# Second experts: the first expert's tokens gathered alone, the others' gathering put behind its gate and up products

## The chip, the cores and the metric

The kernel runs on one core of one Trainium2 chip. The core has five engines with a queue of instructions each: TensorE (PE in the profile, with its weight loads as PEld), VectorE (DVE), ScalarE (ACT), GpSimd (POOL) and SyncE (SP), which here issues the large weight transfers. Engines wait for each other through semaphores. The metric is device time in microseconds (us) of the whole program, inputs in device memory to output in device memory; the median of several executions counts.

## The reference, cut to what matters

The program is a chain of two network blocks on 256 tokens of width 1024 in float32. The change lies in the last part of the second block, a mixture of 8 experts of which every token uses 2:

```python
def _moe(h, router, wg, wu, wd):                       # h: 256 x 1024
    probs = jax.nn.softmax((hf @ router), axis=-1)     # 8 experts
    top_p, top_i = lax.top_k(probs, 2)
    top_p = top_p / jnp.sum(top_p, -1, keepdims=True)
    gates = jnp.sum(one_hot(top_i, 8) * top_p[..., None], axis=1)
    for e in range(8):
        out = out + gates[:, e:e+1] * _swiglu(hf, wg[e], wu[e], wd[e])

def _swiglu(h, wg, wu, wd):                            # wg, wu: 1024 x 1408, wd: 1408 x 1024
    return (jax.nn.silu(h @ wg) * (h @ wu)) @ wd

h = layer_norm(alpha * h + f)                          # f: the experts' sum; the end of the program
```

## The kernel before, in words

Everything ahead of the second experts is left as it is. There the kernel computes for each expert only the tokens that chose it. A rank table orders the experts by their token counts; in the order of work (x = 0 to 7) experts x = 0, 2, 3, 4 and 5 are "wide" and get 96 token columns, x = 1, 6 and 7 get 64. The first one in the order of work is a fixed expert whose columns begin at column 0 of the sorted list.

**Gathering.** DVE builds a one-hot matrix `Gs1` (256 tokens by 512 sorted places, in two halves of 256 places; semaphore `one_hot` counts them). PE multiplies the normalized rows `xrow` with it in 8 jobs named `xm` (function `place`): job i makes two of the eight 128-row slices of one half in a PSUM bank, with four matmuls of 256 columns. ACT empties each job with two activations that also scale and shift, into `XSm`, 128 x 8 x 608: all columns of all experts. POOL then copies the 96 columns of one expert from `XSm` at an offset that it reads from a table into one of two buffers `XG2` (function `columns`, semaphore `m_xg`), one copy for each expert. `job` hands out the PSUM bank of a job (by `psum`) and waits until that bank's earlier job is emptied, `empty_all` waits until all jobs are emptied (semaphore `mm_free` counts the emptied ones, `mm_done` the finished ones).

**Products.** PE's order is the list `MORDER`: gate 0, up 0, gate 1, down 0, up 1, gate 2, down 1, up 2, and so on, at the end gate 7, up 7, down 6, down 7. Gate products write the banks P0 to P2, up products P3 to P5, down products P6 and P7. Each weight matrix comes in four quarters of 1.44 MB (down: three of 1.57 MB and one of 1.05 MB), so 96 loads in all, into a ring of 10 slots. For a wide expert PE first multiplies its 64 low columns with quarters 0 and 1, then its 32 high columns with all four quarters, then the low columns with quarters 2 and 3.

**Loads.** SP issues the 96 loads in the order of the list `MLOADS` and, from the eleventh on, waits ahead of each until PE is done with the quarter that lies in its slot (`m_used`, `m_gate`, `m_up`, `m_down`). The slots are handed on in the order in which PE uses the quarters: the loads 10 to 13, counted from 0, wait for the four quarters of gate 0, 14 to 17 for those of up 0, 18 to 21 for gate 1, 22 and 23 for the first two of down 0. The first ten loads are gate 0, up 0 and the first half of down 0.

**Around the products.** ACT makes the sigmoid of the gate product from PSUM, DVE multiplies gate, sigmoid (`m_gl`) and up product (`m_act`), and transposes the result in 32 x 32 blocks (`lay`, semaphore `m_at`); its buffer `glA` lies in the memory of `Gs1`. PE may begin gate x + 1 when DVE has read gate x (`m_gl`). ACT copies the down product out (`out_`, semaphore `m_ys`), POOL writes it to device memory. The experts x = 6 and 7 don't go that way: PE adds their rows straight to the tokens with a weighted one-hot matrix (`scatter`), which DVE builds (`Gw2`), PE turns (job `gt1`) and ACT copies.

Of the kernel before, what the change touches and what calls it, by code (L numbers as in the profile page):

```python
# [6 lines left out]
ALU = mybir.AluOpType  # L7
# [3 lines left out]
KT = D // 128  # L11
# [209 lines left out]
def build(nc, a, out, where1, where2):  # L221
    ctx = ExitStack()
    with ctx:
# [302 lines left out]
        for l in range(2):  # L526
# [4 lines left out]
            if l:  # L531
                jobs += [("rt1", 2), ("rkn1", 1), ("xm", 8), ("gt1", 1), ("last1", 1)]
            else:
                jobs += [("lbA0", 1), ("lbB0", 1)]
# [8 lines left out]
        def psum(stage, n):  # L543

            if stage in ("dt", "seg", "wo"):
                return P[n % 2]
            if stage == "rt0":
                return P[2 + n - START["rt0"]]
            if stage == "wT0":
                return P[3]  # L550
            if stage == "gt1":
                return P[7]
            if stage == "rt1":
                return P[4]
            if stage == "rkn1":
                return P[6]
            return P[2 + n % 2] if stage in PAIRED else P[n % 4]

# [285 lines left out]
        def _(pe):  # L844
# [403 lines left out]
            def m_sweep():  # L1248
# [43 lines left out]
                def down(x):  # L1292
                    aT = aTA if x < 7 else aTL
                    for s0 in (0, 2):
# [18 lines left out]
                        for part in parts:  # L1313
                            for s in (s0, s0 + 1):
                                last = part(s)
                                if part is parts[-1]:
                                    used(last, x, "down", s)
                        if x == 7 and s0 == 0:
                            pe.wait_ge(S("m_ys"), ys_done(7))
                            pe.wait_ge(S("m_act"), 8)  # L1320
                            scatter(0, ys64)

                for x, kind in MORDER:
                    if kind == "gate":
                        pe.wait_ge(S("m_xg"), x + 1)
                        wait(pe, "m_gl", x)
                        gate_or_up(x, kind)
                    elif kind == "up":
                        wait(pe, "m_act", x)
                        gate_or_up(x, kind)  # L1330
                        if x == 0:
                            pe.wait_ge(S("one_hot"), 4)
                            b = job("gt1", 0)
                            for j in range(2):
                                for c in range(2):
                                    at = 256 * j + 128 * c
                                    last = turn(b[:, at:at + 128], Gw2[j][:, c, :])
                            done(last)
                    else:
                        pe.wait_ge(S("m_at"), x + 1)  # L1340
                        if x:
                            pe.wait_ge(S("m_ys"), ys_done(x))
                        else:
                            pe.wait_ge(S("mm_free"), START["gt1"] + 1)
                        down(x)
                pe.wait_ge(S("m_ys"), ys_done(8))
# [266 lines left out]
            for l in range(2):  # L1613
# [268 lines left out]
                if l:  # L1882
                    router(1, 8)
                    keep(P[7], 8)
                    pe.wait_ge(S("turn_free"), 24 + 8)
                    for i in range(8):
                        place(job("xm", i), i // 4 + 1, i % 4, xrow, Gs1)
                empty_all()
                if l:
# [41 lines left out]
        def _(dve):  # L1931
# [521 lines left out]
            def m_sweep():  # L2453

                dve.wait_ge(S("pool_set"), 6)
                dve.wait_ge(S("mm_done"), START["xm"] + 8)
                for j in range(2):
                    for c in range(2):
                        ins = ts(Gw2[j][:, c, :].rearrange("p (r s) -> p r s", s=CAP64),
                                 iota2[:, 0:CAP64].unsqueeze(1).to_broadcast([128, 2, CAP64]),  # L2460
                                 kw2[j][:, c:c + 1], kw2[j][:, 2 + c:3 + c], ALU.is_equal, ALU.mult)
                        if c:
                            mark(ins, "one_hot")
                        else:
                            V(ins)

                def gate(x):
# [20 lines left out]
                def lay(x):  # L2488
# [12 lines left out]
                    else:  # L2501
                        ins.then_inc(S("m_at"), 1)

                for x in range(8):
                    gate(x)
                    up(x)
                    lay(x)
                    if x == 2:
                        dve.wait_ge(S("router"), 16 * 9)
# [386 lines left out]
        def _(act_):  # L2896
# [278 lines left out]
            def m_sweep():  # L3175
# [16 lines left out]
                for x in range(8):  # L3192
                    gate(x)
                    if x:
                        out_(x - 1)
                    else:
                        n, b = ready("gt1")
                        fn(GT2[0], b[:, 0:N], ACT.Copy)
                        F(n, fn(GT2[1], b[:, N:2 * N], ACT.Copy))
                out_(7)  # L3200

            def m_general():
# [36 lines left out]
            for l in range(2):  # L3239
# [100 lines left out]
                if l:  # L3340
# [18 lines left out]
                    router(1, 8)  # L3359
                    for i in range(8):  # L3360
                        n, b = ready("xm", i)
                        p, q = i % 4, i // 4
                        for kk in range(2):
                            k = 2 * p + kk
                            ins = fn(XSm[:, k, 256 * q:256 * q + 256], b[:, 256 * kk:256 * kk + 256], ACT.Identity,
                                     scale=gsp[:, k:k + 1], bias=bsp[:, k:k + 1])
                            if kk:
                                F(n, ins)
                            else:
                                A(ins)  # L3370
                else:
                    table(ACT.Ln)
# [17 lines left out]
        def _(pool):  # L3390
# [163 lines left out]
            def m_sweep():  # L3554
# [5 lines left out]
                pool.wait_ge(S("cnt_ready"), 2)  # L3560
                pool.wait_ge(S("mm_free"), START["xm"] + 4)
                columns(0)
                pool.wait_ge(S("mm_free"), START["xm"] + 8)
# [146 lines left out]
```

## Time and profile before

| What | Value |
|---|---|
| median of 3 runs | 2724.64 us (2715.22 to 2725.04) |
| the profiled execution | 2721.12 us, its span 2719.5 us |
| PE busy | 2535.1 us, 93% of the span |
| DVE, ACT, POOL busy | 33%, 20%, 14% |
| the stretch of the gathering and the second experts | 2358 to 2706 us of the span |

All durations below are of the one profiled execution; times of day are us from the start of its span. The 3.5 us between its own time and the median are within the spread of the runs. Of the page, the second part is read first here: in the last seven slices of the span (68 us each), the transfers run at 240, 342, 423, 424, 423 and 301 GB/s after four slices at 63 to 135. So the stretch of the second experts is one in which both PE and the transfers are close to full, and how they hang together has to be read from the trace in time order.

### The profile page before, as it was taken

How to read it: one execution, taken by the hardware profiler on the slowest of the kernel's cores; microseconds unless marked ns; L12 is line 12 of the kernel's file. 1: busy time of each engine (PE TensorE's matmuls, PEld its weight loads, DVE VectorE, ACT ScalarE, POOL GpSimd, SP SyncE). 2: the span in 40 equal slices, each digit the busy share in tenths (PEclk: the TensorE clock that was granted, in tenths of full speed). 3: DMA queues.
4: the chain of work that ended last, by engine and by line, in shares of the span. 5: the costliest groups of instructions: out<-in, count | busy, mean ns of one | idle time of the engine just before them, and what ended most of it. 6: DMA issues, size and time to landing. Idle time of an engine off the chain costs nothing. (4 is left out here: it accounts for less than half of the span.)

```text
span 2719.5 us, 38564 instructions
## 1 busy us (share of the span) xinstructions
PE 2535.1 (93%) x15435; PEld 1514.9 (56%) x15435; DVE 886.7 (33%) x1613; ACT 540.6 (20%) x1085; POOL 382.2 (14%) x509
## 2 busy tenths in 40 slices
PE   7999989999999999899998689999999999999996
PEld 4446667886433334234333268787887787844442
DVE  4667377023111111111111135452012446513223
ACT  2221244102212122122121122321001323310001
POOL 2000355101111111111111100221110011100110
PEclk8999999999999999999999899999999999999998
DMA  7334653349999999999999961127443211589997
GB/s 264 124 127 157 209 177 113 128 155 392 419 419 419 420 420 419 420 420 419 419 420 419 420 234 63 63 68 278 147 139 135 93 63 63 240 342 423 424 423 301
DMA packets 170713, 734.16 MB, mean 270 GB/s; under 512 B 14036, under 2 KB 43376, under 8 KB 108960
## 3 DMA queue, kind: packets, MB, share of 16 engines
q1 hardware_dynamic: 163440, 712.03, 66.0%
q0 software_dynamic: 6688, 19.43, 1.9%
q8 instruction: 126, 2.06, 0.3%
q14 instruction: 59, 0.48, 0.0%
q10 hardware_dynamic: 400, 0.15, 0.0%
HBM read 718.71 MB, written 12.85 MB: 269 GB/s over the span
## 5 line engine op out<-in xcount | busy, mean ns | idle before, releaser
L849 PE MATMUL P<-R 128*32 128x256 f32 (+11 forms) x7652 | 1017.3, 428 | 90.0 <-DMA R<-in_w_down 30.2
L849 PEld LDWEIGHTS P<-R 128*64 128x64 f32 (+5 forms) x7652 | 504.4, 143 | 563.9 <-issue 395.4
L849 PE MATMUL P<-R,WS 128*128 128x256 f32 (+1 forms) x2160 | 571.5, 424 | 5.6 <-ACT R L2901 2.3
L2901 ACT ACTIVATE R<-P 128x256 f32<-128x256 f32 (+4 forms) x373 | 175.8, 477 | 1630.8 <-PE P L849 1335.0
L849 PEld LDWEIGHTS P<-R,WS 128*128 128x128 f32 x2160 | 406.1, 191 | 151.2 <-issue 104.1
L849 PE MATMUL P<-WS,R 128*32 128x256 f32 (+4 forms) x2648 | 392.0, 494 | 32.1 <-DMA WS<-in_w_gate_up 12.7
L849 PE MATMUL P<-xT,WS 128*128 128x256 f32 (+2 forms) x1728 | 399.6, 384 | 6.7 <-ACT xT L2901 3.5
L849 PEld LDWEIGHTS P<-xT,WS 128*128 128x128 f32 (+2 forms) x1728 | 317.2, 188 | 68.0 <-issue 17.6
L849 PEld LDWEIGHTS P<-WS,R 128*32 128x32 f32 (+2 forms) x2648 | 140.0, 128 | 247.5 <-issue 181.6
L1950 DVE TENSOR_TENSOR R<-P,R 128x512 f32<-128x512 f32 (+2 forms) x166 | 93.9, 579 | 503.6 <-PE P L849 454.3
L3505 POOL PARTITION_BROADCAST R<-R x180 | 120.9, 672 | 699.6 <-DMA R<-in_b_gate_up 344.4
L1953 DVE TENSOR_SCALAR R<-R,small 128x128 f32<-128x128 f32 (+3 forms) x154 | 39.9, 300 | 533.6 <-PE P L852 339.5
L2901 ACT ACTIVATE R<-R 128x512 f32<-128x512 f32 (+4 forms) x232 | 146.2, 635 | 314.7 <-DVE R L2543 189.5
L1950 DVE TENSOR_TENSOR R<-R 128x512 f32<-128x512 f32 (+6 forms) x219 | 149.8, 684 | 46.8 <-ACT R L2901 39.4
L3398 POOL TENSOR_TENSOR R<-R 128x256 f32<-128x256 f32 (+4 forms) x80 | 73.6, 922 | 309.4 <-DVE R L2543 182.4
L1956 DVE SCALAR_TENSOR_TENSOR R<-R,VC 128x512 f32<-128x512 f32 (+1 forms) x168 | 112.0, 667 | 11.0 <-POOL R L3398 5.1
L852 PEld LDWEIGHTS P<-C,R 128*128 128x128 f32 (+1 forms) x477 | 58.2, 161 | 98.5 <-issue 84.5
L1950 DVE TENSOR_TENSOR R<-R,P 128x512 f32<-128x512 f32 (+1 forms) x100 | 65.7, 657 | 139.1 <-PE P L849 124.8
L2901 ACT ACTIVATE R<-P,modT,n1s 128x64 f32<-128x64 f32 (+1 forms) x288 | 86.2, 405 | 63.1 <-PE P L852 63.1
L852 PE MATMUL P<-C,R 128*128 128x128 f32 (+1 forms) x477 | 87.2, 298 | 11.9 <-DMA R<-in_c_ctx 4.9
L2901 ACT ACT_TABLE_LOAD x46 | 59.0, 1283 | 53.9 <-PE P L849 42.4
L2542 DVE COPY R<-P 128x256 f32<-128x256 f32 x22 | 9.4, 426 | 180.6 <-PE P L849 180.6
(243 smaller groups left out, 930.7 us busy)
## 6 DMA issues: line engine op xcount, KB each, us to landing
R<-in_w_gate_up SPq DMA_DIRECT2D x167, 1024.0 KB, 26.4
WS<-in_w_gate_up SPq DMA_DIRECT2D x89, 1024.0 KB, 26.6
R<-in_w_down SPq DMA_DIRECT2D x85, 1024.0 KB, 26.6
WS<-in_w_in SPq DMA_DIRECT2D x60, 1024.0 KB, 7.6
WS<-in_w_down SPq DMA_DIRECT2D x43, 1024.0 KB, 26.5
R<-in_moe_w_gate SPq DMA_DIRECT2D x22, 1408.0 KB, 14.3
R<-in_moe_w_up SPq DMA_DIRECT2D x18, 1408.0 KB, 16.6
WS<-in_w_mod SPq DMA_DIRECT2D x24, 1024.0 KB, 7.7
```

The lines of the kernel that those rows point to most:

```text
L849: return nc.tensor.matmul(out, lhsT, rhs, start=start, stop=stop, skip_group_check=True)
L852: return nc.tensor.transpose(out, in_, ident[0:in_.shape[0], 0:in_.shape[0]])
L1950: return v.tensor_tensor(out=out, in0=a_, in1=b_, op=op)
L1953: return v.tensor_scalar(out, in_, s1, s2, op0, op1)
L1956: return v.scalar_tensor_tensor(out=out, in0=in0, scalar=s, in1=in1, op0=op0, op1=op1)
L2542: V(v.tensor_copy(gl[:, j % 2, :], b[:, 0:N]))
L2901: return nc.scalar.activation(out, in_, f, **kw)
L3398: return g_.tensor_tensor(out=out, in0=a_, in1=b_, op=op)
L3505: g_.partition_broadcast(out_[0:s * t + s, 0:8 * s], brow[row:row + 1, c0:c0 + 8 * s], channels=s * t + s).then_inc(S("a_bias"), 1)
```

## The change

The list of jobs gets two new ones, `xe`, ahead of the eight `xm`. Each makes four slices of the first 96 sorted places (the first expert's) with eight matmuls of 96 columns, and ACT empties it with four activations of 96 columns straight into `XG2`, so POOL's copy for the first expert goes. The eight `xm` stay as they are but are spread over the order of PE: job 0 ahead of gate 0, jobs 1 to 3 between gate 0 and up 0, followed by `empty_all`, and jobs 4 to 7 between up 0 and gate 1. They get the banks P4 to P7. ACT empties jobs 1 to 7 after the sigmoid of gate 0. DVE waits for all eight jobs ahead of its first product, because that overwrites `Gs1`, and builds `Gw2` after its first `lay` rather than ahead of the first product; PE turns `Gw2` after gate 1 rather than after up 0. At the end of the program, the four matmuls that add expert 6 to the tokens (`scatter(0)`) stand ahead of down 7 rather than in its middle.

```diff
-                jobs += [("rt1", 2), ("rkn1", 1), ("xm", 8), ("gt1", 1), ("last1", 1)]
+                jobs += [("rt1", 2), ("rkn1", 1), ("xe", 2), ("xm", 8), ("gt1", 1), ("last1", 1)]
 # psum
+            if stage in ("xe", "xm"):
+                n -= START["xe"]
+                return P[4 + n % 4] if n < 6 else P[6 + n % 2]
 # PE, down
-                        if x == 7 and s0 == 0:
-                            pe.wait_ge(S("m_ys"), ys_done(7))
-                            pe.wait_ge(S("m_act"), 8)
-                            scatter(0, ys64)
 # PE, the loop over MORDER
                     if kind == "gate":
                         pe.wait_ge(S("m_xg"), x + 1)
                         wait(pe, "m_gl", x)
                         gate_or_up(x, kind)
-                    elif kind == "up":
-                        wait(pe, "m_act", x)
-                        gate_or_up(x, kind)
                         if x == 0:
+                            for i in range(1, 4):
+                                place(job("xm", i), 1, i, xrow, Gs1)
+                            empty_all()
+                        if x == 1:
                             pe.wait_ge(S("one_hot"), 4)
                             b = job("gt1", 0)
...
+                    elif kind == "up":
+                        wait(pe, "m_act", x)
+                        gate_or_up(x, kind)
+                        if x == 0:
+                            for i in range(4, 8):
+                                pe.wait_ge(S("mm_free"), START["xm"] + i - 1)
+                                place(job("xm", i), 2, i - 4, xrow, Gs1)
                     else:
...
+                        if x == 7:
+                            pe.wait_ge(S("m_act"), 8)
+                            scatter(0, ys64)
                         down(x)
 # PE, ahead of the experts
-                    for i in range(8):
-                        place(job("xm", i), i // 4 + 1, i % 4, xrow, Gs1)
-                empty_all()
+                    pe.wait_ge(S("one_hot"), 1)
+                    for i in range(2):
+                        b = job("xe", i)
+                        for kk in range(4):
+                            for c in range(2):
+                                last = mm(b[:, CAP0 * kk:CAP0 * kk + CAP0], xrow[:, c, 4 * i + kk::KT],
+                                          Gs1[:, c, 0:CAP0], c == 0, c == 1)
+                        done(last)
+                    place(job("xm", 0), 1, 0, xrow, Gs1)
 # DVE: the four operations that build Gw2 become weighted()
+                dve.wait_ge(S("mm_done"), START["xm"] + 8)
                 for x in range(8):
                     gate(x)
                     up(x)
                     lay(x)
+                    if x == 0:
+                        weighted()
 # ACT, the loop over the experts
                     gate(x)
-                    if x:
-                        out_(x - 1)
-                    else:
+                    if x == 0:
+                        for i in range(1, 8):
+                            gathered(i)
+                    if x == 1:
                         n, b = ready("gt1")
...
+                    if x:
+                        out_(x - 1)
 # ACT, ahead of the experts
+                    for i in range(2):
+                        n, b = ready("xe", i)
+                        for kk in range(4):
+                            k = 4 * i + kk
+                            ins = fn(XG2[:, 0, k, :], b[:, CAP0 * kk:CAP0 * kk + CAP0], ACT.Identity,
                                      scale=gsp[:, k:k + 1], bias=bsp[:, k:k + 1])
...
+                    act_.sem_inc(S("m_xg"), 1)
+                    gathered(0)
 # POOL
-                pool.wait_ge(S("mm_free"), START["xm"] + 4)
-                columns(0)
                 pool.wait_ge(S("mm_free"), START["xm"] + 8)
                 columns(1)
```

How this moves instructions on PE is shown at three places. R is the large buffer in on-chip memory, WS a second one for weights, P0 to P7 are the PSUM banks; the gathering's matmuls have 256 columns (or 96), those of gate and up 352. `ring` semaphores stand for landed loads.

PE ahead of gate 0, before (the last two of the eight `xm` jobs, then gate 0):

```order
L849 MATMUL P1<-R 128x256 [waits one_hot,mm_free]
L849 MATMUL P1<-R 128x256 x3
L849 MATMUL P2<-R 128x256 [waits one_hot,mm_free]
L849 MATMUL P2<-R 128x256 x3
L849 MATMUL P0<-R 64x352 [waits ring4,ring5,m_xg,mm_free]
```

The same place in the change, from the first gathering matmul on:

```order
L852 MATMUL P4<-R 128x96 [waits mm_free,one_hot,turn_free]
L852 MATMUL P4<-R 128x96 x7
L852 MATMUL P5<-R 128x96 [waits mm_free]
L852 MATMUL P5<-R 128x96 x7
L852 MATMUL P6<-R 128x256 [waits one_hot,mm_free]
L852 MATMUL P6<-R 128x256 x3
L852 MATMUL P0<-R 64x352 [waits ring5,ring4,m_xg]
```

Eight jobs of 256 columns stood ahead of gate 0, now two of 96 columns and one of 256 do, and the job of 256 columns waits with `mm_free` until both `xe` jobs are emptied.

PE between gate 0 and up 0, before:

```order
L849 MATMUL P1<-R 64x352 x2
L849 MATMUL P3<-R 64x352 [waits ring1,ring0]
L849 MATMUL P3<-R 64x352
L849 MATMUL P4<-R 64x352 x2
L849 MATMUL P3<-R 64x352 x2
```

And in the change:

```order
L852 MATMUL P1<-R 64x352 x2
L852 MATMUL P7<-R 128x256 [waits one_hot,mm_free]
L852 MATMUL P7<-R 128x256 x3
L852 MATMUL P4<-R 128x256 [waits one_hot,mm_free]
L852 MATMUL P4<-R 128x256 x3
L852 MATMUL P5<-R 128x256 [waits one_hot,mm_free]
L852 MATMUL P5<-R 128x256 x3
L852 MATMUL P3<-R 64x352 [waits ring1,ring0,mm_free]
```

Three jobs stand in between, and up 0 has a wait on `mm_free` that it did not have: its banks P4 and P5 must be emptied.

PE between up 0 and gate 1, before:

```order
L849 MATMUL P4<-WS,R 64x352 x2
L852 MATMUL P7<-C1,R 128x128 [waits mm_free,one_hot]
L852 MATMUL P7<-C1,R 128x128 x3
L849 MATMUL P0<-R 64x352 [waits ring2,m_gl,m_xg]
L849 MATMUL P0<-R 64x352
```

And in the change, from the third of the four jobs there on (two of the same form, in P6 and P7, stand ahead of it):

```order
L852 MATMUL P6<-R 128x256 [waits one_hot,mm_free]
L852 MATMUL P6<-R 128x256 x3
L852 MATMUL P7<-R 128x256 [waits one_hot,mm_free]
L852 MATMUL P7<-R 128x256 x3
L852 MATMUL P0<-R 64x352 [waits ring2,m_gl,m_xg]
```

The four turning matmuls (from C1, the constants) have gone to behind gate 1, four gathering jobs have come; the waits of gate 1 have the same names, but `m_gl` and `m_xg` now come after the last of these jobs.

## Rows read from the trace of the kernel before

**Rows 1.** Two stretches: busy us of each engine (instructions), granted clock, DMA share, GB/s.

```profile
2378.00:2389.00 11.00, 9.69 (x67) 6.05 (x70) 1.39 (x4) 3.13 (x6) 1.15 (x3) 1.00 0.02 7
2418.00:2690.00 272.00, 263.43 (x2122) 112.69 (x2118) 77.57 (x108) 12.71 (x30) 24.93 (x42) 0.99 1.01 423
```

**Rows 2.** The chain of waits, in order of time: start, us, what.

```profile
2412.59 226.31 PE P L849 x1920
```

**Rows 3.** SP's issues of weight loads: start, us, what.

```profile
2389.14 1.62 SPq L717 DMA_DIRECT2D R<-in_moe_w_down  x2
...
2428.99 1.63 SPq L717 DMA_DIRECT2D WS<-in_moe_w_gate  x2
```

**Rows 4.** The load issued at 2395.34: KB, us to landing.

```profile
R<-in_moe_w_gate SPq DMA_DIRECT2D x1, 1408.0 KB, 6.1
```

**Rows 5.** The load issued at 2428.99, the first behind down 0.

```profile
WS<-in_moe_w_gate SPq DMA_DIRECT2D x1, 1408.0 KB, 9.5
```

**Rows 6.** PE in order of time: start, us, instruction, [idle before <-releaser].

```profile
2366.04 15.45 PE L849 MATMUL P<-R 128*128 128x256 f32 x64
2382.80 21.95 PE L849 MATMUL P<-R 128*64 128x352 f32 x192 [1.31 <-ACT R L2901]
...
2411.93 0.66 PE L852 MATMUL P<-C,R 128*128 128x128 f32 x4
2412.52 9.69 PE L849 MATMUL P<-R 128*64 128x352 f32 x64
2422.03 8.05 PE L849 MATMUL P<-WS,R 128*64 128x512 f32 x72
```

**Rows 7.** PE from 2335 to 2383, groups: shapes, count, busy us, mean ns.

```profile
L849 PE MATMUL P<-R,xT 128*128 128x9 f32 x32 | 4.1, 237 | 0.0
```

**Rows 8.** ACT in order of time, as rows 6.

```profile
2381.59 1.16 ACT L2901 ACTIVATE R<-P,extra 128x256 f32<-128x256 f32 x2 [0.76 <-PE P L849]
2397.60 1.28 ACT L2901 ACT_TABLE_LOAD   x1 [14.85 <-PE P L849]
2398.90 1.18 ACT L2901 ACTIVATE R<-P 128x352 f32<-128x352 f32 x3
2412.62 0.66 ACT L2901 ACTIVATE R<-P 128x256 f32<-128x256 f32 x2 [12.55 <-PE P L852]
```

**Rows 9.** The page's groups of instructions: an ACT group of the first block.

```profile
L2901 ACT ACTIVATE R<-P,modT,n1s 128x64 f32<-128x64 f32 (+1 forms) x288 | 86.2, 405 | 63.1 <-PE P L852 63.1
```

**Rows 10.** POOL in order of time: the copy for expert 1.

```profile
2383.47 0.83 POOL L3558 COPY R<-R 128x768 f32 x1 [6.69 <-ACT R L2901]
```

**Rows 11.** DVE in order of time.

```profile
2385.43 1.49 DVE L1953 TENSOR_SCALAR R<-R,small 128x128 f32<-128x128 f32 x4 [9.31 <-POOL small L3568]
2399.46 1.39 DVE L1950 TENSOR_TENSOR R<-P,R 128x352 f32<-128x352 f32 x3 [12.54 <-ACT R L2901]
...
2413.54 6.45 DVE L2497 STREAM_TRANSPOSE R<-R 32x352 f32<-32x352 f32 x8
2420.00 0.81 DVE L2451 STREAM_TRANSPOSE R<-R 128x352 f32<-128x352 f32 x1
```

**Rows 12.** PE in order of time, from down 6 to the end of down 7.

```profile
2665.40 4.28 PE L849 MATMUL P<-WS,R 128*64 128x352 f32 x16 [2.08 <-DMA WS<-in_moe_w_up]
2670.03 2.59 PE L849 MATMUL P<-WS,R 128*64 128x352 f32 x16 [0.36 <-DMA WS<-in_moe_w_up]
...
2684.78 4.51 PE L849 MATMUL P<-WS,R 128*64 128x512 f32 x20 [2.01 <-DMA WS<-in_moe_w_down]
2691.02 2.79 PE L849 MATMUL P<-R 128*64 128x512 f32 x12 [1.73 <-DMA R<-in_moe_w_down]
2694.63 4.71 PE L849 MATMUL P<-R 128*64 128x512 f32 x20 [0.81 <-DMA R<-in_moe_w_down]
2699.27 4.51 PE L849 MATMUL P<-WS,R 128*64 128x512 f32 x20
```

**Rows 13.** One of these stretches: engines' busy us, granted clock, DMA share, GB/s.

```profile
2665.40:2669.70 4.30, 4.28 (x16) 1.66 (x16) 0.00 (x0) 0.00 (x0) 0.00 (x0) 0.60 1.03 426
```

More of the change, by code:

```diff
@@ L1885, in _ @@
                     pe.wait_ge(S("turn_free"), 24 + 8)
-                    for i in range(8):
-                        place(job("xm", i), i // 4 + 1, i % 4, xrow, Gs1)
-                empty_all()
+                    pe.wait_ge(S("one_hot"), 1)
[7 more added lines that the diff above has]
+                    place(job("xm", 0), 1, 0, xrow, Gs1)
+                else:
+                    empty_all()
                 if l:
@@ L2453, in m_sweep @@
             def m_sweep():
[L2455 to L2463, printed above, removed]
-                        else:
-                            V(ins)
                 def gate(x):
@@ L2502, in lay, with weighted @@
                         ins.then_inc(S("m_at"), 1)
+                def weighted():
+                    dve.wait_ge(S("pool_set"), 6)
+                    for j in range(2):
+                        for c in range(2):
+                            ins = ts(Gw2[j][:, c, :].rearrange("p (r s) -> p r s", s=CAP64),
+                                     iota2[:, 0:CAP64].unsqueeze(1).to_broadcast([128, 2, CAP64]),
+                                     kw2[j][:, c:c + 1], kw2[j][:, 2 + c:3 + c], ALU.is_equal, ALU.mult)
+                            if c:
+                                mark(ins, "one_hot")
+                            else:
+                                V(ins)
+                dve.wait_ge(S("mm_done"), START["xm"] + 8)
                 for x in range(8):
@@ L3193, in m_sweep @@
                     gate(x)
-                    if x:
-                        out_(x - 1)
-                    else:
+                    if x == 0:
+                        for i in range(1, 8):
+                            gathered(i)
+                    if x == 1:
                         n, b = ready("gt1")
@@ L3199, in m_sweep, with gathered @@
                         F(n, fn(GT2[1], b[:, N:2 * N], ACT.Copy))
+                    if x:
+                        out_(x - 1)
                 out_(7)
+            def gathered(i):
+                n, b = ready("xm", i)
+                p, q = i % 4, i // 4
+                for kk in range(2):
+                    k = 2 * p + kk
+                    ins = fn(XSm[:, k, 256 * q:256 * q + 256], b[:, 256 * kk:256 * kk + 256], ACT.Identity,
+                             scale=gsp[:, k:k + 1], bias=bsp[:, k:k + 1])
+                    if kk:
+                        F(n, ins)
+                    else:
+                        A(ins)
             def m_general():
@@ L3359, in _ @@
                     router(1, 8)
[L3360 to L3365, printed above, removed]
+                    for i in range(2):
[3 more added lines that the diff above has]
+                            ins = fn(XG2[:, 0, k, :], b[:, CAP0 * kk:CAP0 * kk + CAP0], ACT.Identity,
                                      scale=gsp[:, k:k + 1], bias=bsp[:, k:k + 1])
-                            if kk:
+                            if kk == 3:
                                 F(n, ins)
```

## The prediction, made before the result was known

> **What bounds the kernel now.** I read the page's slices first, then the transfers by stretch, then the chain of waits, and last PE, ACT, POOL and DVE in order of time around the change. Transfers stand still from 2378 to 2389 (7 GB/s) and from 2418 to 2690 run at 423 GB/s, 1.01 of the engines' time: full, without a hole [rows 1]. The hole ends with SP's issue at 2389.14 [rows 3]: the first ten loads fill the ring, and the eleventh waits until PE is through with the first quarter of gate 0, which began at 2382.80 [rows 6], so 6.3 us after that start. PE is as full: 263.4 of 272 us, and the chain shows it working 226.31 us from 2412.59 without a wait [rows 1, 2]. Only in the last 60 us does PE wait for loads, up to 2.08 us at a time [rows 12]. So two things run at nearly the same pace: PE frees slots, the queue fills them. The end is set by when the last load lands. What counts for this change is by how much the queue falls behind or gets ahead before it is full for good, and that is settled at the first load behind down 0: issued at 2428.99, it landed 9.5 us later, while a load with hardly any queue ahead of it took 6.1 [rows 3 to 5]. From there the queue never runs dry.
>
> **Ahead of gate 0.** Before, 32 gathering matmuls, 64 passes, took 15.45 us from 2366.04, 1.93 a job; ACT emptied the last in 1.16, and gate 0 began at 2382.80 [rows 6, 8]. Now come 16 matmuls of 96 columns, 32 passes. The trace has none of that size. From below, passes of 9 columns take 4.1/32 = 0.128 us with a full weight load each [rows 7], so 4.1 us; from above, those of 256 columns take 0.241 [rows 6], so 7.7. I take 6.0, nearer to the upper row, since its weights are the same ones. Then ACT empties the second job with four activations of 96 columns: between 0.30 each (the busy time of those of 64 columns, 86.2/288; their mean is 0.405) and 0.58 (1.16/2) [rows 8, 9]; I take 0.43, so 1.75 in all. `job("xm", 0)` waits for that, and stands ahead of gate 0 with its 1.93. So 2366.0 + 6.0 + 1.8 + 2.0 = 2375.8: gate 0 starts 7.0 us earlier, and SP's first new load goes out at about 2382. POOL's copy for expert 0 and its 0.8 us were hidden behind the gathering and are worth nothing.
>
> **Between gate 0 and up 0.** Gate 0 took 14.8 us (2382.80 to ACT's start on it at 2397.60) [rows 6, 8], so it ends at 2390.6. Three gathering jobs, 5.8 us, follow on PE: 2396.4. ACT meanwhile does the sigmoid (1.28 + 1.18 [rows 8]) until 2393.1 and two of the jobs, and empties the third 1.2 us after PE has made it. `empty_all` lets up 0 start at 2397.6. Before, it started at 2397.6: the whole gain of 7.0 us is given back here. The loads 10 to 13 come 7 us earlier, but 14 to 17, which up 0 frees, come when they did, and the hole in the queue has only moved.
>
> **Between up 0 and gate 1.** Up 0 ended at 2411.9 [rows 6], and does again. Four jobs take 7.7 us: 2419.6. Then ACT needs 1.2, and POOL, which before began its copy 0.72 us after ACT's last activation and took 0.83 [rows 8, 10], is done at 2422.4. DVE's three products of gate 0 also start only now, since they overwrite the one-hot matrix, but are done after 1.39 [rows 11], at 2421.0. Gate 1 waits for both and starts at 2422.4 instead of 2412.5: 9.9 us late. Behind it on PE stands everything else.
>
> **Between gate 1 and down 0.** Gate 1 took 9.5 us [rows 6]: 2431.9. DVE needs another 1.4 for the up product, 6.45 + 0.81 for the transposes and 1.49 for the weighted one-hot [rows 11], with gaps 2431.3, just in time for the four turning matmuls (0.66 [rows 6]). They end at 2432.5, ACT finishes the sigmoid of gate 1 (two of its 0.39) at about 2432.7 and then copies their result in 0.66 [rows 8]; down 0 waits for that. Before, this copy lay beside gate 1. Down 0 starts at 2433.5 instead of 2422.03: 11.5 us late.
>
> **The loads.** The load behind down 0 is issued 11.5 us later, and 9.5 - 6.1 = 3.4 us of its wait was queue, which is gone by then: the queue falls behind by 11.5 - 3.4 = 8.1 us. After that it is full as before, and the 8.1 stay to the end. PE is 3.4 us further behind than the queue; in the last 60 us, where it waits for loads, its waits take that up [rows 12]. The page "DMA: Bandwidth & Descriptors" of the Trainium skill (section "Anatomy of one DMA") gives a transfer a fixed 2.0 us and its bytes over 436 GB/s; for a load of 1.44 MB an estimate from it is 5.3 us, against the 6.1 measured here behind a nearly empty queue. By it the lag would be 0.8 us smaller.
>
> **The end.** The four matmuls of `scatter(0)` take 4.71 - 2.79 = 1.92 us and stood behind the second quarter of down 7, after the last wait for a load [rows 12]. Now they run from 2689.9 (when ACT has copied down 6 out), in the wait of 1.73 us that PE has there anyway, and end 0.9 us after the first quarter lands; its 2.79 us end at 2694.7, the second's at 2697.5. If the third has landed by then, PE is done 1.8 us earlier than before; if it lands as long after the second as that after the first (3.6 us, at 2698.2), 1.1. I take 1.4. All times here move together with the lag of the loads.
>
> **Sum.** +8.1 - 1.4 = +6.7 us on the profiled execution's 2721.12, so 2727.8. The median of the three runs lies 3.5 higher; I take the middle of both, 2722.9, as the kernel's time before, and forecast 2729.6. That is 0.25% slower, and for this kernel within 0.5% (13.6 us) is what a measurement can't tell from no change.
>
> **Rivals.** *The early start counts and the moved jobs don't.* If the queue, once restarted, had enough to do until gate 1, only its start would matter: 7.0 us earlier plus 1.4 at the end, 2714.5. For it speaks that ACT, DVE and POOL are nearly idle there (row of 2378 to 2389). Against it: PE is not, and the jobs are PE's work, not theirs. It decides if gate 1 starts by 2412.5, so if the seven jobs and their two handovers cost PE no more than the 7.0 us won; I count 16.9.
>
> *The queue takes up PE's lag.* If the pace of 423 GB/s had a reserve after a hole, or the end hung on PE alone with its waits as slack, only the end's 1.4 us would be left: 2721.5. Against it speaks the full share of 1.01.
>
> *The clock falls.* The change gives PE waits of about 1.8 us (`xe` emptied), 1.2 (ahead of up 0), 2.8 (ahead of gate 1) and 1.0 (ahead of down 0) where it had one of 1.31. After a wait of 2.08 us, 16 matmuls took 4.28 us instead of 2.59, at a granted clock of 0.60, so partly at 1.2 instead of 2.4 GHz; after waits of 2.01 and 1.73 the same matmuls ran at their usual pace [rows 12, 13]. One such fall, ahead of gate 1, costs 1.7 us: 2731.3. If all four waits cost as much, and the half clock stretches the passes of `xe` to their upper bound (+1.7), it is 4 x 1.7 + 1.7 = 8.5 more: 2738.1, slower beyond what can be told from no change. It decides that from all four waits on; with fewer the forecast only moves within its range. The page "TensorE: Matmul & The Clock Gate" of the Trainium skill (section "HAM oscillation — how this bites in real kernels") has this as a rule: short bursts of matmuls between waits run at the half clock each time. The trace agrees for the wait of 2.08 us and not for that of 2.01; by the rule this rival would be likelier than I make it.
>
> *It doesn't do what it says.* ACT would still be ahead of gate 0 with all eight jobs if `xe` waited for something late; its waits (`turn_free`, the first `one_hot`) were both past before 2366.04, where the first job began, so I give this nothing of its own.
>
> **How the numbers follow.** Forecast with its bounds 0.68, early start counts 0.08, queue takes it up 0.10, clock falls more than once 0.14. The forecast's own range: `xe` between its rows moves it by -1.9 to +1.7, its activations by about 0.5 either way, the end by 0.4, one fall of the clock by +1.7, and the spread of the runs by about 5; that is 2723 to 2738. The range for 8 in 10 goes from 2719, which takes in the second rival, to 2739, which leaves out the worst of the clock. Faster by over 0.5% (under 2711) would need more than the whole first rival: 0.03. Slower by over 0.5% (above 2738) is most of the last rival: 0.11. Within 0.5%: 0.86.
>
> **What would show it.** In the changed profile: gate 0's first matmul 7 us earlier, near 2376; up 0 near 2397.6, unmoved; gate 1 near 2422 with a wait on POOL ahead of it, down 0 near 2433.5 with one on ACT; the hole in the transfers shorter ahead of the first new load, with two new ones of some 7 us near 2396 to 2404 and 2416 to 2424; the load behind down 0 landing about 8 us later than at 2438.5; four matmuls of 512 columns ahead of down 7. It is wrong if up 0 starts well ahead of 2397 and gate 1 by 2415, or if the transfers after 2440 are not full, or if the end moves by another amount than the landing of the last load.

## The result, and the profile after

The changed kernel took 2735.75 us (median of 8 runs, 2730.97 to 2737.51), the kernel before 2723.0 (8 runs, 2714.53 to 2725.04). The ratio is 1.005, with a 95% interval of 1.0042 to 1.0059: 12.75 us slower, where 6.7 were forecast. Eight runs of each do tell 0.5% from no change, which the forecast had called too little to tell. Before the router's matmuls nothing is changed, but the time to get there differs by up to 2.8 us between the executions traced here. So all comparisons of traces below count from the router's first matmul, at 2358.46 before and 2358.50 after. The way from there to the end of the span was 361.04 us before and 375.10 after: 14.06 us more in the two profiled executions. (Line numbers of helpers move: L849 before is L852 after, L717 is L720.)

PE after, in the columns of [rows 6]:

```profile
2366.08 7.75 PE L852 MATMUL P<-R 128*128 128x96 f32 x32
2375.81 24.28 PE L852 MATMUL P<-R 128*128 128x256 f32 x160 [1.97 <-ACT R L2922]
2401.40 7.46 PE L852 MATMUL P<-R 128*64 128x352 f32 x64 [1.31 <-ACT R L2922]
...
2416.04 8.05 PE L852 MATMUL P<-R 128*128 128x256 f32 x32
2427.07 11.23 PE L852 MATMUL P<-R 128*64 128x352 f32 x64 [2.98 <-POOL R L3596]
2438.24 0.66 PE L855 MATMUL P<-C,R 128*128 128x128 f32 x4
2439.88 8.10 PE L852 MATMUL P<-WS,R 128*64 128x512 f32 x72 [0.98 <-issue]
```

The order and the waits are those of the forecast: `xe`, a wait on ACT, one job with gate 0 and three jobs behind it (one group of 160 passes), up 0 behind a wait on ACT, four jobs, gate 1 behind a wait on POOL, the four turning matmuls, down 0. What differs is size. Down 0 began at 2422.03 before [rows 6] and now at 2439.88: 17.8 us later, where 11.5 were forecast.

ACT after, as [rows 8]: the second job of `xe`, then the first of `xm`.

```profile
2373.93 1.82 ACT L2922 ACTIVATE R<-P,extra 128x96 f32<-128x96 f32 x4 [2.06 <-PE P L852]
2379.43 1.16 ACT L2922 ACTIVATE R<-P,extra 128x256 f32<-128x256 f32 x2 [3.67 <-PE P L852]
```

Four activations of 96 columns took 1.82 (1.75 forecast). The job `xm` 0 began at 2375.81 and ACT could take it at 2379.43, so it took 3.6 us instead of 1.93. The next view shows why, by stretches in the columns of [rows 1] (after PE comes PEld, the weight loads): the passes of `xe` in two parts, that job, the start of gate 1, and then the transfers.

```profile
2366.10:2372.20 6.10, 6.10 (x28) 6.10 (x27) 5.01 (x32) 1.73 (x4) 0.00 (x0) 1.00 1.01 424
2372.20:2373.80 1.60, 1.60 (x7) 1.39 (x6) 1.33 (x9) 0.00 (x0) 0.00 (x0) 0.50 0.98 415
2375.80:2379.40 3.60, 3.59 (x10) 2.64 (x12) 0.22 (x3) 0.00 (x0) 0.00 (x0) 0.55 0.69 289
2427.00:2433.00 6.00, 5.93 (x30) 2.74 (x32) 5.88 (x8) 0.00 (x0) 1.16 (x4) 0.73 0.17 31
...
2378.00:2389.00 11.00, 11.00 (x100) 4.90 (x99) 0.00 (x0) 1.13 (x2) 0.00 (x0) 0.95 0.24 77
2398.50:2408.00 9.50, 8.19 (x63) 4.31 (x66) 0.00 (x0) 2.03 (x4) 0.00 (x0) 1.00 0.22 90
2418.00:2430.00 12.00, 9.02 (x36) 7.04 (x37) 5.71 (x10) 4.52 (x8) 1.97 (x4) 0.87 0.45 184
2450.00:2690.00 240.00, 236.04 (x1943) 102.88 (x1941) 64.40 (x93) 11.30 (x27) 24.98 (x42) 1.00 1.01 422
```

The first row has the full clock, and the weight loads are busy in all of its 6.10 us. From 2372.20 on the granted clock is 0.50, which is 1.2 GHz, while PE still works on `xe`; its wait on ACT begins only at 2373.83. In that job and at the start of gate 1 the granted clock is 0.55 and 0.73: PE was partly at 1.2 GHz, as in [rows 13]. The transfers show the two new holes that were forecast (90 and 184 GB/s), 4 to 8 us later than forecast, and are full at 422 GB/s behind them, at the pace of before.

SP's issues of after, and the landing of the load behind down 0, as [rows 3 to 5]:

```profile
2385.66 1.51 SPq L720 DMA_DIRECT2D R<-in_moe_w_down  x2
...
2413.93 2.70 SPq L720 DMA_DIRECT2D WS<-in_moe_w_up  x2
2431.39 2.70 SPq L720 DMA_DIRECT2D R<-in_moe_w_up  x2
...
2446.88 1.63 SPq L720 DMA_DIRECT2D WS<-in_moe_w_gate  x2
```

```profile
WS<-in_moe_w_gate SPq DMA_DIRECT2D x1, 1408.0 KB, 5.9
```

It goes out at 2446.88 instead of 2428.99 and lands in 5.9 us instead of 9.5: the queue in front of it, 3.6 us, is gone, and it lands 14.25 us later (2452.78 less 2358.50, against 2438.49 less 2358.46). The end is 14.06 later, within 0.2 us of that. Part of this is luck, as the issue and the landing of the last of the 96 loads show, before and after:

```profile
2672.80 0.33 SPq L717 DMA_DIRECT2D WS<-in_moe_w_down  x1
WS<-in_moe_w_down SPq DMA_DIRECT2D x1, 1024.0 KB, 27.9
...
2687.03 0.33 SPq L720 DMA_DIRECT2D WS<-in_moe_w_down  x1
WS<-in_moe_w_down SPq DMA_DIRECT2D x1, 1024.0 KB, 28.8
```

It lands 15.1 us later, counted from the router, so the lag grew by another 0.8 on the way, and the moved `scatter(0)` takes 1.0 off at the end (the forecast had no growth and 1.4).

The end of PE after, as [rows 12]:

```profile
2699.23 6.21 PE L852 MATMUL P<-WS,R 128*64 128x512 f32 x20 [2.18 <-DMA WS<-in_moe_w_down]
2706.18 7.29 PE L852 MATMUL P<-R 64*128 64x512 f32 x32 [0.74 <-issue]
2713.41 4.51 PE L852 MATMUL P<-WS,R 128*64 128x512 f32 x20
```

The scatter's four matmuls of down 6 (8 of the 32 passes of the middle row) no longer stand behind the second quarter of down 7. The first row, the second half of down 6, took 6.21 instead of 4.51 (2684.78 in [rows 12]), since the clock fell there too. That cost the end nothing that can be seen: counted from the landing of the last load, it is as early as in e1_tail below, where this row took 4.51.

### The profile page after: what moved, and what is told of

It is laid out like the page before. It is cut to its first block, busy times and chain, and to the rows that moved or that the text cites. A ratio compares the mean times of both kernels' runs of the same rounds, so it can differ in the third digit from the quotient of the medians.

```text
span 2733.6 us, 38631 instructions
## 1 busy us (share of the span) xinstructions
PE 2540.1 (93%) x15467; PEld 1521.8 (56%) x15467; DVE 886.5 (32%) x1613; ACT 544.3 (20%) x1093; POOL 382.0 (14%) x508
## 4 chain that ended last, share of the span: by engine, by line
PE 48%; SPq 12%; DMA 8%; DVE 3%; issue 2%; ACT 1%; POOL 0%; POOLq 0%; DVEq 0%; ACTq 0%; PEldq 0%
PE P L852 46%; SPq L777 11%; DMA R<-in_w_gate_up 3%; DMA WS<-in_w_gate_up 2%; DVE R L1968 2%; PE P L855 1%; DMA WS<-in_ffn_w_up 1%; DMA R<-in_w_down 1%; DMA WS<-in_moe_w_down 1%; SPq L742 1%; SPq L761 1%; ACT R L2922 0%; DVE R L1974 0%; ACT L2922 0%; DVE R L2796 0%
## 5 line engine op out<-in xcount | busy, mean ns | idle before, releaser
L852 PE MATMUL P<-R 128*64 128x512 f32 (+10 forms) x7684 | 1026.1, 428 | 93.8 <-DMA R<-in_w_down 32.0
L852 PEld LDWEIGHTS P<-R 128*64 128x64 f32 (+5 forms) x7684 | 512.7, 144 | 568.5 <-issue 393.5
L852 PE MATMUL P<-R,WS 128*128 128x256 f32 (+1 forms) x2160 | 571.0, 424 | 5.7 <-ACT R L2922 2.3
L852 PEld LDWEIGHTS P<-R,WS 128*128 128x128 f32 x2160 | 405.7, 191 | 151.0 <-issue 104.6
L852 PE MATMUL P<-WS,R 128*32 128x256 f32 (+4 forms) x2648 | 388.5, 489 | 37.1 <-DMA WS<-in_w_down 15.5
L852 PE MATMUL P<-xT,WS 128*128 128x256 f32 (+2 forms) x1728 | 399.6, 384 | 6.7 <-ACT xT L2922 3.5
L852 PEld LDWEIGHTS P<-xT,WS 128*128 128x128 f32 (+2 forms) x1728 | 317.2, 188 | 68.0 <-issue 17.6
L852 PEld LDWEIGHTS P<-WS,R 128*32 128x32 f32 (+2 forms) x2648 | 139.1, 126 | 250.0 <-issue 180.2
```

What stands on the lines that cost most here:

```text
L852: return nc.tensor.matmul(out, lhsT, rhs, start=start, stop=stop, skip_group_check=True)
```

## The experiments

For each run the table gives, against the kernel before and counted from the router's first matmul, by how much the load behind down 0 was issued and landed later, the last load landed later, and the end of the span came later (us, one profiled execution each), and the ratio of times. At the same issue, a landing differs by up to 0.8 us between executions (e1_tail).

| Run | issue | landing | last landing | end | ratio (95%) |
|---|---|---|---|---|---|
| after | +17.9 | +14.3 | +15.1 | +14.1 | 1.005 (1.0042 to 1.0059) |
| e1_tail | -0.1 | +0.8 | +0.7 | -0.3 | 1.000 (0.9991 to 1.0009) |
| e2_delay3 | +2.9 | +0.7 | +1.0 | +1.1 | 1.0004 (0.9995 to 1.0013) |
| e3_delay12 | +11.6 | +8.0 | +9.0 | +8.9 | 1.0036 (1.0024 to 1.0048) |
| e4_warm | +15.3 | +11.6 | +12.6 | +11.6 | 1.0049 (1.0035 to 1.0062) |
| e5_contig | +10.8 | +7.9 | +8.0 | +7.2 | one run alone: 2727.98 beside 2721.58 |
| e6_onegap | +10.3 | +11.3 | +11.1 | +10.1 | 1.0036 (1.0022 to 1.005) |
| e7_quarter | +1.6 | +2.3 | +0.8 | +0.6 | 1.0007 (0.9998 to 1.0016) |
| e8_best | 0.0 | 0.0 | 0.0 | -0.5 | 0.9997 (0.9988 to 1.0006) |
| e9_best2 | -2.7 | -1.9 | -3.1 | -3.6 | 0.9984 (0.9975 to 0.9993) |
| e10_delayup | +11.6 | +11.3 | +11.3 | +11.3 | 1.0041 (1.0027 to 1.0055) |

In the four runs that leave `scatter(0)` where it was (e2, e3, e7, e10) the end moves as the last landing does, to 0.2 us. In the others it comes 0.5 to 1.0 us earlier than that.

**The end alone** (e1_tail): the kernel before with the move of `scatter(0)` and nothing else.

```diff
 # PE, ahead of down 7; its old place in the middle goes as in the change
+                        if x == 7:
+                            pe.wait_ge(S("m_act"), 8)
+                            scatter(0, ys64)
                         down(x)
```

> The kernel before with one part of the change: the four matmuls that add expert 6 to the tokens stand ahead of down 7. Theory (they move from behind the last weight loads into a wait that PE has anyway): 1.1 to 1.8 us faster than before, 0.9994 of it. Rival (the last load sets the end and they were hidden): no difference, 1.0000.

Measured: 2722.0 us beside 2721.87, no difference. PE of this run, from the second half of down 6 on (the row of 32 passes is the scatter and the first half of down 7):

```profile
2687.52 4.51 PE L849 MATMUL P<-WS,R 128*64 128x512 f32 x20 [1.68 <-DMA WS<-in_moe_w_down]
2692.78 7.41 PE L849 MATMUL P<-R 64*128 64x512 f32 x32 [0.74 <-issue]
2701.05 4.51 PE L849 MATMUL P<-WS,R 128*64 128x512 f32 x20 [0.87 <-DMA WS<-in_moe_w_down]
```

PE gets to the third quarter early and now waits 0.87 us there for its load. The loads set the end, and of the 1.92 us taken out of their way 1.0 is left: the end comes 0.3 earlier though the last load lands 0.7 later in this execution. The medians don't show it.

**A delay ahead of down 0** (e2_delay3, e3_delay12): the kernel before with filler passes that nobody reads, 6 or 26 matmuls.

```diff
 # PE, ahead of down 0
+                            keep(P[7], 6)          # 26 in the other
                         down(x)
```

> The kernel before with 6 idle matmuls of 256 columns (12 passes of 0.23 us, 2.8 us) on PE ahead of down 0 and nothing else. Theory (the load behind down 0 has 3.4 us of queue ahead of it, so only what down 0 is late beyond 3.4 us moves the end): 0, at most 0.3 us slower. Rival (every us that PE loses there moves the end): 2.8 us slower, 1.0010.

> The same with 26 idle matmuls (52 passes, 12.0 us) ahead of down 0. Theory: 12.0 - 3.4 = 8.6 us slower, 1.0032. Rival 1 (PE's lag counts whole): 12.0 us, 1.0044. Rival 2 (the transfers take it up later on): under 2 us.

Measured: 2722.6 and 2730.76 us beside 2721.87. In the traces 2.9 us of delay cost 1.1 at the end of the span, 11.6 cost 8.9. So a delay of this load counts, less 2 to 3 us of queue, and the full queue gives nothing of it back in the 280 us that follow. That the queue takes anything off rests on the traces: the intervals of both ratios also contain the value for a delay that counts whole (1.0010 and 1.0044), and the 1.1 of the short delay is near what executions differ by. The interval of the long one excludes that it costs under 2 us.

**The clock** (e4_warm): the changed kernel with filler ahead of `xm` 0 and of gate 1.

```diff
+                    keep(P[7], 4)
                     place(job("xm", 0), 1, 0, xrow, Gs1)
...
+                            pe.wait_ge(S("mm_free"), START["xm"] + 7)
+                            keep(P[6], 6)
```

> The changed kernel with idle matmuls in two of PE's waits: 4 (1.9 us) ahead of the first gathering job of 256 columns, 6 (2.8 us) ahead of gate 1. Theory (after each of these waits PE ran at 1.2 GHz for a while, which cost 1.7 us each time, and both count in full): that job back to 1.93 us, gate 1 back to 9.5, and 3.4 us off the changed kernel, so 9.3 us slower than before, 1.0034. Rival (the waits alone cost, the clock is hidden): as the changed kernel, 12.7 us slower, 1.0047.

Measured: 2734.5 us, 12.6 slower than before, where the change is 12.75 slower. The times of the two can't be told apart; in the trace the end comes 2.4 us earlier than the change's, where 3.4 were expected. PE:

```profile
2375.36 2.89 PE L852 MATMUL P<-C 128*128 128x256 f32 x8
2378.08 22.77 PE L852 MATMUL P<-R 128*128 128x256 f32 x160
...
2424.69 2.75 PE L852 MATMUL P<-C 128*128 128x256 f32 x12
2427.84 9.69 PE L852 MATMUL P<-R 128*64 128x352 f32 x64 [0.39 <-POOL R L3599]
```

With filler ahead of it, gate 1 takes 9.69 again, as in [rows 6]; of the 2.5 us that down 0 comes earlier than in the change, this is 1.5, and 1.0 was won ahead of gate 0. The first filler itself is slow (0.36 us a pass against 0.23 in the second) though no wait stands ahead of it. So the first fall comes with the passes of `xe`, with or without a wait, as the row of 2372.20 above shows for the change itself. The second did not come in this run, which has no long wait there; e5 will show that the wait alone does not bring it.

**Contiguous weights** (e5_contig): in the changed kernel PE loads, for each gathering matmul, 128 neighbouring elements of a row as weights instead of every eighth. The experts get their features in another order by it, so what they compute is another product of the same size.

```diff
 # the weights of each matmul, in the helper for 96 columns and in place()
-xrow[:, c, 4 * i + kk::KT]
+xrow[:, c, 128 * (4 * i + kk):128 * (4 * i + kk) + 128]
-rows[:, c, 2 * p + kk::KT]
+rows[:, c, 128 * (2 * p + kk):128 * (2 * p + kk) + 128]
```

> The changed kernel with one thing altered: the gathering's weights are 128 neighbouring columns of the token rows instead of every eighth one (so the experts get the rows in another order of features). It asks what one pass of 96 columns costs, 0.242 us in the changed kernel. Theory (a pass is as long as its weight load, and the load of every eighth element is slow): the 32 passes of 96 columns fall from 7.75 to about 4.1 us, those of 256 columns from 0.241 to about 0.22 us each. Rival (the weight load costs the same, the stride doesn't matter): 7.75 us again.

Measured: 2727.98 us in its one run, and 6.9 us less than the change from the router on. PE:

```profile
2365.67 3.71 PE L852 MATMUL P<-R 128*128 128x96 f32 x32
...
2411.02 7.17 PE L852 MATMUL P<-R 128*128 128x256 f32 x32
2421.17 9.69 PE L852 MATMUL P<-R 128*64 128x352 f32 x64 [2.98 <-POOL R L3596]
```

Passes of 96 columns take 0.116 us instead of 0.242, those of 256 columns 0.224 instead of 0.25. So the change cuts the passes ahead of gate 0 from 256 columns to 96 but not the time of a pass (0.242 against 0.241 before): with strided weights, a pass costs the load of its weights. The clock is not the reason: in the change it was full in 6.10 of the 7.75 us of the passes of 96 columns, and PEld was busy in all of these 6.10. And gate 1 ran at its usual 9.69 behind the same wait of 2.98 us: the fall of the clock is not certain.

**All seven jobs in one place** (e6_onegap): the changed kernel with `xm` 1 to 7 between gate 0 and up 0, and `gt1` and `Gw2` as before, so that nothing stands between up 0 and gate 1.

```diff
-                            for i in range(1, 4):
-                                place(job("xm", i), 1, i, xrow, Gs1)
-                            empty_all()
+                            for i in range(1, 8):
+                                if i > 3:
+                                    pe.wait_ge(S("mm_free"), START["xm"] + i - 1)
+                                place(job("xm", i), i // 4 + 1, i % 4, xrow, Gs1)
+                            pe.wait_ge(S("mm_free"), START["xm"] + 4)
...
```

> The changed kernel with all seven later gathering jobs between gate 0 and up 0 and none between up 0 and gate 1; the weighted one-hot, its turning and its copy stand where they stood before. Theory (the end moves by what down 0 is late, less some 3.6 us of queue): gate 0 still 3.4 us early, 13.5 us of jobs behind it, nothing waits ahead of gate 1, so down 0 is 10 to 10.5 us late instead of 17.9 and the end 6.5 us later than before, 1.0024; against the changed kernel 7.5 us faster. Rival (what costs is the gathering on PE behind gate 0, however it is split): as the changed kernel, 1.0047.

Measured: 2732.38 us. Down 0 moved as expected, by 10.3 us, but the end moved by 10.1, not by 6.5: nothing was taken off for the queue. The first two loads that up 0 frees went out at 2403.76 before (first row) and here at

```profile
2403.76 1.54 SPq L717 DMA_DIRECT2D R<-in_moe_w_gate  x2
...
2415.31 1.52 SPq L720 DMA_DIRECT2D R<-in_moe_w_gate  x2
```

which is 55.6 us behind the router's first matmul, against 45.3 before. These loads follow the hole between gate 0's and up 0's; none is queued ahead of them (the first lands in 6.1 us in both), and the loads behind down 0 keep the queue that they had (the first landed in 10.5 us here, 9.5 before).

**The same delay ahead of up 0** (e10_delayup) tests this: the kernel before with the 26 matmuls of e3_delay12, put ahead of up 0.

```diff
+                        if x == 0:
+                            keep(P[5], 26)
                         gate_or_up(x, kind)
```

> The kernel before with 52 filler passes (about 11.5 to 12 us) on TensorE ahead of the second expert's up product of expert 0, where an earlier run had them ahead of the down product and paid 8.9 us. Theory as refined (the queue's lag is the largest of each load's delay less the transfers that it has in hand; the loads that up 0 frees have none in hand, since a hole of the queue stands before them): the delay counts whole, +11.5 to 12 us, ratio 1.0043. Rival (the lag is the same for every load, the delay less 3.4 to 3.6 us in hand): +8 to 8.9 us as with the filler ahead of down 0, ratio 1.0033.

Measured: 2733.28 us beside 2721.74. The load behind down 0 is issued 11.6 us late in both runs, but the end is 11.3 late here and 8.9 there. That is a difference of 2.3 us between two single traces; the intervals of the two ratios overlap. At the landing of that load it is 3.3 us (11.3 and 8.0), well over the 0.8 that executions differ by. With e6 it is the second run in which a delay ahead of up 0 counts whole.

**The early start alone** (e7_quarter): the kernel before with gate 0 and up 0 done quarter by quarter, so that the first slot is freed sooner.

```diff
+                        if x == 0:
+                            for s in (s0, s0 + 1):
+                                low(s)
+                                used(high(s), x, kind, s)
+                            continue
```

> The kernel before with another order within gate 0 and up 0: low and high columns quarter by quarter, so that the first quarter's slot is free 3.6 us after gate 0 starts instead of 6.3, with PE's work unchanged. Theory (from SP's first new load on the queue sets the end, with 2.7 to 3.6 us in hand at down 0): 2.7 us faster, 0.9990. Rival (PE's chain up to down 0 sets the end): no difference.

Measured: 2723.36 us, the same as before. SP and PE of this run:

```profile
2387.66 4.17 SPq L717 DMA_DIRECT2D R<-in_moe_w_down  x2
```

```profile
2383.69 23.10 PE L849 MATMUL P<-R 128*64 128x352 f32 x192 [1.31 <-ACT R L2906]
```

The first load went out 2.4 us earlier from the router on, and that bought nothing. The run does not hold the rest fixed, though: the group became 1.15 us longer than before [rows 6], and the load behind down 0 was issued 1.6 late. e8_best below has the one without the other.

**Ahead of gate 0, done otherwise** (e8_best, e9_best2): both are the kernel before with the end of e1_tail and 5 matmuls of filler ahead of the gathering instead of 8. e8_best adds the order of e7_quarter; e9_best2 lets the eight jobs take the banks P4 to P7, so that gate 0 has no wait for ACT's last emptying.

```diff
 # both
-                    keep(P[7], 8)
+                    keep(P[7], 5)
 # psum, e9_best2
+            if stage == "xm":
+                return P[4 + (n - START["xm"]) % 4]
 # PE, e9_best2: behind gate 0 instead of ahead of it
+                        if x == 0:
+                            empty_all()
```

> The kernel before with that order, with 5 instead of 8 idle matmuls ahead of the gathering (it can begin at its one-hot, 2 us earlier), and with the four matmuls of expert 6 ahead of down 7. Theory: 2.7 + 1.3 to 1.9 + 0.3, so 4.3 to 4.9 us faster than before, 0.9983. Rival (the order within gate 0 doesn't count, the start does): 1.6 to 2.2 us faster, 0.9993.

> The kernel before, with its row's keep-alive passes ahead of gate 0 cut from 8 to 5 (one and a half us of TensorE's chain), the first seven rows of weighted transposes written so that gate 0 need not wait for the last emptying by ScalarE (1.3 us of PE wait), and the first scatter ahead of the last down product. Theory (TensorE's chain to the products that free the first queued buffers sets when the queue of weights runs, and so the end): gate 0, up 0, gate 1 and down 0 come about 2.8 us earlier, the loads behind them too, and the end, with 0.3 of the scatter, about 3.1 us earlier: ratio 0.9989. Rival (the queue is bound by bandwidth at the end and has no more to give, early issue is lost): end within 0.5 us of before.

Measured: e8_best 2720.59 us, no difference; its start ahead of gate 0 was 1.5 us earlier, and the order by quarters took that back by down 0. Its first load went out 3.9 us earlier than before:

```profile
2387.13 4.17 SPq L717 DMA_DIRECT2D R<-in_moe_w_down  x2
```

The load behind down 0 and the last load landed when they did before. So an earlier first load is worth nothing when down 0 comes at its old time. e9_best2 took 2718.27 us beside 2721.74, 0.16% faster and the best of all. (Its expectation speaks of transposes; the edit moves the banks of the gathering jobs.) PE:

```profile
2359.94 4.61 PE L851 MATMUL P<-C 128*128 128x256 f32 x10
2364.39 38.01 PE L851 MATMUL P<-R 128*128 128x256 f32 x256
...
2419.69 8.05 PE L851 MATMUL P<-WS,R 128*64 128x512 f32 x72
```

The gathering runs into gate 0 without a wait (one group of 256 passes), and down 0 comes 2.6 us earlier, counted from the router. The last load lands 3.1 earlier, and the end, with the scatter, comes 3.6 earlier. What the two parts ahead of gate 0 are worth each was not run.

## Why the prediction was right, and where its sizes were off

*The sign and the mechanism held.* The gain at the start is given back by up 0, gate 1 and down 0 follow late, the queue falls behind at the first load behind down 0, and its lag stays to the end. The landing behind down 0 and the end moved together within 1.2 us in all runs but e7 and e9 (1.7 and 1.8). The size did not hold: 12.75 is nearly twice the forecast, and it stays within the stated range because that range has room for the spread of the runs and for one fall of the clock. That landing and end agree to 0.2 us in the change itself is in part luck, as said above.

*Down 0 was 6.3 us later than forecast.* Four sizes make that up. The passes of `xe` took 7.75 us, which was the upper row: +1.75. I chose 6.0 between two rows, though the upper one had the same strided weights; e5 shows that the weights set it. `xm` 0 at the lower clock: +1.7. Gate 1 likewise, 11.17 us to the turning matmuls against 9.51 to down 0 before: +1.7. The remaining 1.2 is small: 0.35 in the last four jobs (8.05 against 7.7), 0.3 in up 0, the rest in handovers.

*Gate 0's start* was forecast 7.0 us earlier; it came at 2379.4, 3.4 earlier than before. An earlier first load alone is worth nothing (e8): up 0, gate 1 and down 0 free the slots that count.

*The clock* was named as a rival: two of its four falls came, ahead of gate 0 and at gate 1. By the rule of the Trainium skill's page "TensorE: Matmul & The Clock Gate" (section "HAM oscillation — how this bites in real kernels") bursts of matmuls that are shorter than the waits between them start at the lower clock each time. The change has no such case: every stretch of matmuls between these waits was longer than the wait behind it (7.75 us of `xe`, then a wait of 1.97), so the rule gave no ground to make this rival likelier. There was a fall behind the waits of 1.97 and 2.98 us and none behind those of 1.31 and 0.98, and behind 2.98 only in one run of two. I priced a fall well (1.7) and gave two of them too little chance. One row was missed for it: behind a wait of 2.47 us, the longest of the last 60 us (the forecast has 2.08), the kernel before had a second fall, 4.49 us for 12 matmuls that take 2.79.

```profile
2675.09 4.49 PE L849 MATMUL P<-R 128*64 128x512 f32 x12 [2.47 <-DMA R<-in_moe_w_down]
```

What a fall costs is shown by gate 1 (11.23 in the change, 9.69 in e4 and e5); that the first hangs on a wait is disproved by e4 and by the change's own row of 2372.20.

*The queue* takes 3.6 us off, as forecast (3.4). e2, e3 and the change give 1.9, 2.7 and 3.8 between issue and end, so the term holds to 1.5 us. The 6.1 that it goes by stands as well: with nothing queued ahead, loads of 1.44 MB landed in 5.7 us (e10) to 6.1. What the forecast lacked is that the queue belongs to the loads of gate 1 and down 0 alone: a delay ahead of up 0 counts whole (e6, e10). In the change that was hidden, since up 0's loads are only 4.1 us late (the third of them at 2413.93 against 2409.82), less than the 14.3 behind down 0.

*The end's -1.4* was too much: counted from the landing of the last load it is 1.0 in the change and in e1, and 0.5 in e8 and e9. I took the middle of two values, and the lower one (1.1, with the third quarter landing late) was the nearer: e1 shows PE's wait for that quarter, 0.87.

Together: 6.7 forecast; +6.3 at down 0, -0.2 for the queue, +0.8 by which the lag grew from the first load behind down 0 to the last, and +0.4 at the end make 14.0, against 14.1 in the traces and 12.75 in the medians. Why the lag grew is open; it is no more than landings differ by. *The rivals:* that the early start counts falls with e8 and with the change itself, that the queue takes up PE's lag with e3 and e10.

What stays open is when the clock falls: the same wait of 2.98 us ahead of gate 1 had a fall behind it in one run and none in another, whose work ahead of the wait differed only in the order of the weights and so in its pace. Each is one traced execution.

## What to carry to other kernels

Where two resources run at the same pace in turn, a change of order costs the largest delay that it gives to any load before the queue is full for good, each delay less what is still queued ahead of that load. An earlier first load is worth nothing by itself. Work put behind an early product delays each product behind it, and its handovers to other engines come on top; work put ahead of it can be shortened in place (e9: a wait and some filler less, with the moved scatter, gained 3.5 us, where the whole reordering lost 12.75). A narrow matmul is only cheaper while its columns, not its weight load, set the pass.

## What was not expected of the hardware

- A pass of a float32 matmul with 128 x 128 weights taken from every eighth element cost 0.242 us at 96 columns and at 256 ([rows 6]: 15.45/64); with neighbouring elements 0.116 at 96 columns and 0.224 at 256 (e5).
- The granted clock fell during the passes of `xe`, without a wait of PE: in the change it was 0.50 from 2372.20 on, 1.6 us before PE's wait began, and in e4, with no wait at all, the 8 passes behind `xe` took 2.89 us, where they take 1.83 at the pace of the second filler (2.75/12). The passes of `xe` that ran at 0.50 were no slower: all 32 took 7.75, 0.242 each, against 0.241 at the full clock before (15.45/64).
